# Cache blocks' matmuls ahead of the main matmuls in each step of a memory attention pipeline

### Which function is being tuned?

```python
def memory_xattn_sublayer(x, ln_g, w_xq, w_xo, mk, mv):
    B, T, _ = x.shape
    h = rmsnorm(x, ln_g)
    q = (h @ w_xq).reshape(B, T, XA_HEADS, XA_DIM).astype(jnp.float32)
    s = jnp.einsum('bthd,bnhd->bhtn', q, mk.astype(jnp.float32)) * (XA_DIM ** -0.5)
    p = jax.nn.softmax(s, axis=-1)
    o = jnp.einsum('bhtn,bnhd->bthd', p, mv.astype(jnp.float32)).reshape(B, T, D_MODEL)
    return x + o.astype(x.dtype) @ w_xo
...
        yp = memory_xattn_sublayer(yp, ln_xa_g[l], w_xq[l], w_xo[l], mk_p, mv_p)
        ys = memory_xattn_sublayer(ys, ln_xa_g[l], w_xq[l], w_xo[l], cache_mem_k[l], cache_mem_v[l])
```

### Which lines change?

In each step the loop over the step's cache blocks stands ahead of the main matmuls instead of behind them. The other four engines' programs are as they were, and so are the buffers and the signals.

```diff
@@ pe_xa
             pe_attn_turn(k, pe, ATTN_AT.index(step - 1))
         if step in ATTN_AT:
             pe_attn_scores(k, pe, ATTN_AT.index(step))
+        for b in CACHE_AT[off]:
+            (pe_cache_keys if m % 2 == 0 else pe_cache_values)(k, pe, m // 2, b)
         if what == "xq":
             pe_xq_half(k, pe, h, u, held)
         else:
...
             pe_xo_tile(k, pe, h, u, held)
-        for b in CACHE_AT[off]:
-            (pe_cache_keys if m % 2 == 0 else pe_cache_values)(k, pe, m // 2, b)
         if step - 2 in ATTN_AT:
             pe_attn_values(k, pe, ATTN_AT.index(step - 2), 1)
```

### What did one profiled run look like?

One profiled execution on the slowest core, in us unless ns is written; L12 is line 12 of the kernel. 1 busy time (PEld: TensorE's weight loads), 2 busy tenths in 40 slices (PEclk: granted clock), 3 DMA queues, 4 the chain that ended last, 5 costly groups with the idle time before them and its releaser, 6 DMA issues.

```text
span 2870.5 us, 35957 instructions; the slowest of 8 cores (2853.3 to 2870.5 us)
## 1 busy us (share of the span) xinstructions
PE 2348.7 (82%) x14433; PEld 1261.4 (44%) x14433; DVE 920.0 (32%) x1298; ACT 470.9 (16%) x857; POOL 192.9 (7%) x220
## 2 busy tenths in 40 slices
PE   1676266675857557888999899899999999999988
PEld 1444243443535333433454444454445444544443
DVE  2322112334233322222234337204331343133406
ACT  3112122222122210000142224200000000000002
POOL 0000100000000000000001111000000000000000
PEclk9888578897979778899999999999999999999999
DMA  9435865555554644337569999445454545544543
GB/s 194 88 65 74 107 119 85 92 72 107 75 109 56 94 62 44 45 44 181 71 96 147 162 155 147 59 61 82 64 74 60 74 59 74 73 60 60 79 83 132
DMA packets 314425, 257.29 MB, mean 90 GB/s; under 512 B 6134, under 2 KB 281942, under 8 KB 310424
## 3 DMA queue, kind: packets, MB, share of 16 engines
q0 software_dynamic: 264832, 190.92, 49.7%
q1 hardware_dynamic: 49432, 64.07, 7.0%
HBM read 425.29 MB, written 20.59 MB: 155 GB/s over the span
## 4 chain that ended last, share of the span: by engine, by line
PE 77%; DMA 8%; DVE 7%; issue 4%; ACT 4%; SPq 0%; DVEq 0%; ACTq 0%; POOL 0%; POOLq 0%
PE PS L345 40%; PE PS L1002 10%; PE PS L364 6%; PE PS L697 4%; PE PS L773 4%; PE PS L752 2%; PE PS L975 2%; DMA RX<-sret 2%; DMA RA<-cv 2%; DMA SL<-w_in 1%; PE PS L377 1%; DMA RX<-xprev 1%; PE PS L355 1%; PE PS L470 1%; DVE RH L1409 1%
## 5 line engine op out<-in xcount | busy, mean ns | idle before, releaser
L345 PE MATMUL PS<-RH,SL 128*128 128x512 bf16 (+1 forms) x6432 | 1083.8, 332 | 21.6 <-DVE RA L1545 14.6
L345 PEld LDWEIGHTS PS<-RH,SL 128*128 128x128 bf16 x6432 | 549.7, 99 | 550.5 <-issue 63.0
L1002 PE MATMUL PS<-SL,RA 128*128 128x512 bf16 x1296 | 282.6, 379 | 0.7
L1771 DVE TENSOR_TENSOR RX<-RX,PS 128x512 f32<-128x512 f32 x360 | 246.2, 687 | 85.4 <-PE PS L1002 52.0
L1751 DVE TENSOR_TENSOR RA<-RA,PS 128x512 bf16<-128x512 f32 x132 | 65.3, 550 | 617.8 <-PE PS L345 616.8
L1362 ACT ACTIVATE RA<-PS 128x512 f32<-128x512 f32 x132 | 55.3, 491 | 900.4 <-PE PS L345 893.5
L1002 PEld LDWEIGHTS PS<-SL,RA 128*128 128x128 bf16 x1296 | 125.8, 98 | 154.7 <-issue 4.9
L377 PE MATMUL PS<-identb,oo 128*128 128x128 bf16 x560 | 50.7, 263 | 102.2 <-ACT oo L1036 65.1
L697 PE MATMUL PS<-SL,RA 128*128 128x512 bf16 x576 | 127.6, 382 | 7.1 <-DVE RX L1638 7.1
L773 PE MATMUL PS<-SL,RA 128*128 128x512 bf16 x576 | 131.9, 383 | 0.0
L364 PE MATMUL PS<-SL,RA 128*128 128x256 bf16 x896 | 121.0, 304 | 6.5 <-ACT RX L1097 5.6
(11 more groups left out here) (185 smaller groups left out, 1718.4 us busy)
## 6 DMA issues: line engine op xcount, KB each, us to landing
SL<-w_in POOLq DMA_DIRECT2D x44, 1024.0 KB, 12.8
SL<-w_gate POOLq DMA_DIRECT2D x22, 1024.0 KB, 9.8
SL<-w_up POOLq DMA_DIRECT2D x22, 1024.0 KB, 9.5
SL<-w_down POOLq DMA_DIRECT2D x22, 1024.0 KB, 8.9
RX<-xp SPq DMA_DIRECT2D x16, 1024.0 KB, 11.2
RA<-ck POOLq DMA_DIRECT2D x32, 512.0 KB, 9.6
RA<-cv POOLq DMA_DIRECT2D x32, 512.0 KB, 14.0
RX<-xprev SPq DMA_DIRECT2D x8, 1024.0 KB, 9.9
```

The costliest lines, as they stand in the source:

```text
L345: ins = pe.matmul(psf(k, b0 + i, n), w[:, kc, 128 * c:128 * c + 128], src[:, kc, t0:t0 + n], start=kc == 0, stop=kc == KC - 1)
L1002: ins = pe.matmul(psf(k, down_bank(n)), k.hid[:, g % 2, k_, 128 * t:128 * t + 128], w[:, k_, co:co + 512], start=k_ == 0, stop=k_ == 3)
L1771: dve.tensor_tensor(out=x, in0=x, in1=psf(k, b), op=ALU.add).then_inc(*S["v_dn"].tick(g, t, cb))
```

### What were the times without the change?

| what | value |
|---|---|
| time, median of 3 runs | 2876.63 us (2873.18 to 2879.26) |
| the profiled execution: its own time | 2872.12 us |
| the profiled execution: span of its slowest core (core 7) | 2870.5 us |
| spans of the eight cores | 2853.3 to 2870.5 us |
| TensorE matmul busy | 2348.7 us (82%) |
| VectorE / ScalarE busy | 920.0 us (32%) / 470.9 us (16%) |
| main matmuls of the stage: `xq` (L752) / `xo` (L773) | 114.5 us / 131.9 us |
| granted TensorE clock from 1570 to 1650 us | 0.98 |
| busy share of the DMA engines from 1570 to 1650 us | 1.01 |

### What was expected?

TensorE was taken to be busy nearly throughout the stage, with short waits. About 6.5 us of copy waits less some 3 us of softmax gain made 3 us more, 2876.6 to 2879.6; the prediction was 2879.5 us, range 2872.5 to 2888.

### Faster or slower?

Run time went up by 0.58%.

The kernel became slower. Its median is 2895.84 us against 2879.26 us; the ratio is 1.0058 with a 95% interval of 1.0040 to 1.0076, which is 16.7 us on the 2876.6 us of before. (Ratios leave out executions in which one die ran at a lower clock, which happens whatever the kernel.)

A forecast was written before the change was run, and what follows sets the result against it.

The forecast's parts named there:

- the wait for ScalarE's copy: At each round's first block, behind the turn's transposes: TensorE waits bare for ScalarE's copy, costing about 6.5 us in all.
- a gain at the keys' softmax: Ahead of the keys' turn: the last key blocks end earlier, VectorE takes the maximum earlier, saving some 3 us in all.
- longer waits for cache loads: At the cache buffers' ring: buffers come free earlier, next blocks are wanted as much earlier; load waits, 6.6 us, stay.
- the prediction's own rows: Profile rows for the last round: the copy began 2.5 us after the transposes, ScalarE being busy; stall near 2.9 us.

### Why was the prediction wrong?

The prediction was 2879.5 us, in effect no change, with 2888 us as its upper end; the kernel took 2895.84 us, by the ratio 16.7 us more than the kernel before. The prediction put a price on the wait for ScalarE's copy and on a gain at the keys' softmax, both the right way. It put longer waits for cache loads at nothing and had no slower matmuls in its sum.

**The loss has two main causes of similar size: cache loads that land too late behind weight loads, and the bare wait for ScalarE's copies.** In the stage the waits for cache loads grew by 5.0 us and those for the copies by 8.7, and slower matmuls behind both kinds of stall took 3.6 us (means of eight cores). With the loads' order on the queue changed alone, 9.2 of the 16.7 us came back; with the first block of each round alone moved ahead in the kernel before, which brings in the copies' wait, that kernel lost 8.9 us. By the mean of the eight cores' spans the change cost 18.3 us, and taking away the one (the weight loads issued behind the next cache load) gave 7.5 of it back, taking away the other (a constant in place of the copied turn) 8.1; so neither can be called the larger.

**The loads.** Each step's main matmuls free weight buffers, and each cache block's matmuls free a cache buffer; GpSimd's one queue issues both kinds of load in program order, and each waits there for its buffer. Moved ahead of the main matmuls, a block frees its buffer just behind the previous step's main matmuls, so the next cache load goes out directly behind the one or two weight loads of 1,024 KB each that those main matmuls release, where it had gone out 3 to 4 us behind them. Five of a core's 60 cache loads that wait for a buffer stand so, none before. They went out 2.5 us sooner after the weight loads but landed only 1.7 us sooner, while their blocks are wanted a whole piece of main matmuls (3.6 or 4.5 us) sooner; TensorE's waits for these five grew from 1.2 to 6.1 us. With the weight loads issued behind the next step's cache load, and nothing else changed, they landed 7.3 us after their issue instead of 15.9, and the 9.2 us came back; the same line in the kernel before gained nothing, so it is no gain of its own. And with the weight loads put right ahead of the cache loads in the kernel before, no matmul moved, that kernel lost 17.5 us, though some loads were also held in the queue for over 6 us there.

**The step that failed** is "its next block is wanted that much earlier too, so I expect the waits for loads to stay". It shifted when a buffer comes free and when the block is wanted by the same piece of main matmuls, and took the load between them to land that much earlier as well. But the queue also carries weight loads, whose place behind the main matmuls did not move, and the cache load lands behind their bytes. The waits did not stay at 5.3 us but came to 10.3.

**The bare wait for ScalarE's copy was seen, at 6.5 us.** It measured 8.7 us of standing (7.4 for the values' copy, 1.3 for the output's, forecast at about 5.9 and 0.7). The first three turns of the values measured 0.9, 1.0 and 1.5 us, where about 1 us each was forecast. The last cost most, as forecast, but 3.6 to 4.0 us against 2.9, because ScalarE has a norm with a table load in hand; the prediction's own rows give 3.3 us there, as the copy began 2.3 us after the last transpose had ended and takes 1.0. With the first block of each round alone moved ahead, the kernel before lost 8.9 us; the stage of its profile has 7.4 us of this standing and 4.3 of slower matmuls.

**Slower matmuls were not in the sum at all.** The same matmuls of the stage took 3.6 us more, 314.3 against 310.7. At the last turn, behind the two stalls of 2.70 and 3.63 us, the granted clock averaged 0.63 and 0.86 over two stretches of 10 us, and the next piece of main matmuls took 5.85 us (mean of eight cores) where it had taken 4.18. On one core, behind a wait of 6.22 us for a cache load, a piece of 32 main matmuls took 5.95 us where it had taken 4.51.

**The gain was nearly right.** The wait for the keys' softmax fell by 2.1 us, where 3 us were forecast.

**The causes are not a sum.** A stall in front of a round's first block gives the loads time. With the copy's wait alone taken away, by a constant in its place, only 4.9 us came back by the slowest core (8.1 by the mean of the spans), since the load waits rose from 10.3 to 14.1 us. With both the copy's wait and the queue's order taken away the kernel was 0.9 us over the kernel before, with an interval of 6 us to either side. So the two account for most of the loss. The mean of the cores' spans was still 3.5 us longer there, and a rest of that size may have other causes, which were not tested.

### What carries over to other kernels?

When a use of a buffer is moved in one engine's program, look at the queue that refills it: what else does that queue carry, which of its waits ends at the place that the move passed, and does the load now stand behind a wait, or more closely behind the bytes of other loads? Place a wait in front of long independent work only if nothing can end late there; an engine that works in order can't use the work behind it. And do not add up stalls in a pipeline with loads in flight: taking one away can lengthen the next, so test the causes one by one and together.

### What did the runs show of the hardware?

Cache loads of 512 KB issued directly behind one or two weight loads of 1,024 KB on GpSimd's queue landed 15.9 us after their issue; the same five loads, issued with the weight loads behind them, landed after 7.3 us. Issuing them 2.5 us sooner behind the weight loads brought their landing only 1.7 us forward. I had not expected the order of loads a few microseconds apart to weigh about as much as the wait that the matmuls' own order laid bare. Nor that stalls of 2.70 and 3.63 us would still be seen in the clock later: in the 10 us that began 2.3 us after the second had ended the granted clock was 0.86 on average, though TensorE was busy for all 10 of them.
